# Causal attention on eight cores: two score buffers of two PSUM banks each, one exponential per four key tiles, the diagonal joined to the last unit

## The chip, the cores and the metric

The kernel runs on the 8 cores of one Trainium2 chip. Each pair of cores works on one of four sequences of 8192 rows; a core owns half of its sequence's rows. The cores exchange nothing. The time is that of the slowest core, in microseconds of device time, as the median of several runs.

## What is computed

One transformer block: a normalisation with a modulation, one wide projection, a gated spatial mixer, block-sparse attention, a merge, and a mixture of 32 experts. The part that matters here is the attention. Each of 8 heads of width 64 attends, for every query, to the block of 256 keys that holds it (causally) and to the three best of the earlier blocks:

```python
gate = jnp.einsum('bhtd,bhnd->bhtn', q, k_mean)          # a score of each block of 256 keys
_, sel = lax.top_k(jnp.where(past, gate, -jnp.inf), 3)
s_sel = jnp.einsum('hqd,hqnld->hqnl', q_blk, k_sel)      # the three selected blocks
s_own = jnp.einsum('hqd,hld->hqd', q_blk, k_own)         # the own block, causal
prob = jax.nn.softmax(jnp.concatenate([s_sel, s_own], axis=-1), axis=-1)
out = prob @ [v_sel, v_own]
```

The kernel computes the scores against all earlier keys and lets an additive term of -30000 remove the blocks that are not selected.

## The kernel before

A core runs its stages one after the other with a barrier between them: projections (0 to about 1345 us of the profiled execution), attention, merge and routing, the experts, and the final combination. The change touches the attention stage alone (lines 611 to 722).

In this stage the eight heads run one after the other. Of a head, `kta` holds the keys, 96 rows by 8192 columns (64 rows of the head and 32 one-hot rows that carry the -30000), `vsb` the values with a column of ones, which makes the row sums, and `qta` the queries. All three are doubled, and `load_head(h + 1)` loads the next head while head h is computed. The 4096 own query rows of a core are cut into 16 pairs of tiles (`NPAIR`), 256 rows each. Pair i needs 4i + 4 key tiles of 128 keys: 4i + 2 of them whole, two of them cut by the causal triangle.

The work is a list of items. `mk_gov` makes an item of two whole key tiles, `mk_diag` the item of the two diagonal tiles; pair i has 2i + 1 of the first and one of the second, so a head has 272 items and the stage 2176. An item has three parts. `qk` is two matmuls of a key tile with the 256 queries into `pS`, one PSUM bank of 512 columns, of which there are four. `post` is one exponential on ScalarE from `pS` to `pTt` (four buffers); in a diagonal item it covers 384 columns, and two multiplications with the triangle `tri_bf` follow, the first on VectorE, the second on GpSimd. `pv` is four matmuls (three in a diagonal item) of `pTt` with the values into two accumulators `pO`; after the diagonal item VectorE takes the reciprocal of the row sums and scales (lines 688 and 689).

The order is written out by hand (lines 706 to 718). With `LA = 3`, the `qk` of item n is issued before `post` and `pv` of item n - 3. Each engine runs its instructions in the order of the program. TensorE's order is therefore QK(n), PV(n-3), QK(n+1), PV(n-2) and so on, and QK(n) waits until exp(n-4) has read its bank.

Between the items stand transfers that belong to a later stage: `conv(u)` loads one of 96 expert matrices into `cv` (four buffers), converted to bf16, on GpSimd's queue, and stores it to `WB_d` on SP's queue. One is issued at every 22nd item. GpSimd's queue holds these loads and the second masks in the order of the program; a load into `cv` waits until the store from that buffer, four conversions earlier, is through. SP's queue holds the stores and the loads of `load_head`.

The helper `fw.op` sets the semaphores: it remembers each buffer's last writer and readers and puts waits ahead of an instruction. The engines other than TensorE wait also for their own earlier instruction where a buffer was written by it. In the profile all matmuls have line 237, the exponentials line 243, the masks line 252, transfers line 145.

Of the kernel before, what the change touches and what calls it, by code (L numbers as in the profile page):

```python
# [6 lines left out]
F32 = mybir.dt.float32  # L7
BF16 = mybir.dt.bfloat16
I32 = mybir.dt.int32
AF = mybir.ActivationFunctionType  # L10
ALU = mybir.AluOpType
# [158 lines left out]
def build(debug=False, upto=99):  # L170
# [54 lines left out]
    with ExitStack() as gs:  # L225
      try:
# [3 lines left out]
        def SB(st, name, shape, dt):  # L230
            return st.enter_context(nc.sbuf_tensor(name, list(shape), dt))

        def PS(st, name, shape, dt):
            return st.enter_context(nc.psum_tensor(name, list(shape), dt))

        def MM(o, lhsT, rhs, start=True, stop=True, r=(), w=(), sig=True):
            fw.op("pe", lambda e: e.matmul(o, lhsT=lhsT, rhs=rhs, start=start, stop=stop), r, w, sig)  # L237
# [4 lines left out]
        def ACT(o, i, func, r=(), w=(), **kw):  # L242
            fw.op("act", lambda e: e.activation(out=o, in_=i, func=func, **kw), r, w)  # L243
# [7 lines left out]
        def TT(eng, o, a, b, op, r=(), w=()):  # L251
            fw.op(eng, lambda e: e.tensor_tensor(out=o, in0=a, in1=b, op=op), r, w)  # L252
# [29 lines left out]
        tri_bf = SB(gs, "tri_bf", [128, 128], BF16); b_tri = Buf()  # L282
# [21 lines left out]
        with ExitStack() as ph:  # L304
# [18 lines left out]
            for n in range(12):  # L323
                q = n // 3
                p = pm[n % 2]; bp = b_pm[n % 2]
                c0 = (n % 3) * 512
                for kc in range(8):
                    MM(p[:, :], cT[:, kc, :], adaw[q % 2][:, kc, c0:c0 + 512], start=(kc == 0), stop=False,
                       r=[b_cT, b_adaw[q % 2]], w=[bp], sig=False)
# [281 lines left out]
        with ExitStack() as ph:  # L611
            kta = [SB(ph, "kta%d" % i, [96, 8192], BF16) for i in range(2)]; b_kta = [Buf(), Buf()]
            vsb = [SB(ph, "vsb%d" % i, [128, 64, 65], BF16) for i in range(2)]; b_vsb = [Buf(), Buf()]
            qta = [SB(ph, "qta%d" % i, [96, 4096], BF16) for i in range(2)]; b_qta = [Buf(), Buf()]
            pTt = [SB(ph, "pTt%d" % i, [128, 512], BF16) for i in range(4)]; b_pTt = [Buf() for _ in range(4)]
            rden = SB(ph, "rden", [128, 4], F32); b_rden = Buf()
            pS = [PS(ph, "pS%d" % i, [128, 512], F32) for i in range(4)]; b_pS = [PBuf() for _ in range(4)]
            pO = [PS(ph, "pO%d" % i, [128, 512], F32) for i in range(4)]; b_pO = [PBuf() for _ in range(4)]
            cv = [SB(ph, "cv%d" % i, [128, 4096], BF16) for i in range(4)]; b_cv = [Buf() for _ in range(4)]
            w_src = [w_gate.rearrange("e (p k) f -> e p (k f)", k=8), w_up.rearrange("e (p k) f -> e p (k f)", k=8),  # L620
                     w_down.rearrange("e (p k) f -> e p (k f)", k=4)]

            def conv(u):
                e_, m_ = u // 3, u % 3
                c_ = u % 4
                fw.dma("pool", cv[c_][:], w_src[m_][e_], writes=[b_cv[c_]])
                fw.dma("sp", WB_d[m_][e_ * 128:(e_ + 1) * 128, :], cv[c_][:], reads=[b_cv[c_]])

            for bfi in range(2):
                fw.dma("pool", kta[bfi][64:96, :], c_onehot, writes=[b_kta[bfi]])  # L630
                MEMSET("pool", vsb[bfi][:, :, 64:65], 1.0, w=[b_vsb[bfi]])

            def load_head(h):
                bfi = h % 2
                fw.dma("sp", kta[bfi][0:64, :], KT_d[h // 2, (h % 2) * 64:(h % 2) * 64 + 64, :], writes=[b_kta[bfi]])
                vv = V_d[:, h * 64:(h + 1) * 64].rearrange("(t p) d -> p t d", p=128)
                for t8_ in range(8):
                    fw.dma("sp", vsb[bfi][:, t8_ * 8:(t8_ + 1) * 8, 0:64], vv[:, t8_ * 8:(t8_ + 1) * 8, :], writes=[b_vsb[bfi]])
                fw.dma("sp", qta[bfi][:], QT_d[h], writes=[b_qta[bfi]])

            items = []

            def mk_gov(h, i, pr, s, O, bO, first0):
                bfi = h % 2
                K = kta[bfi]; V = vsb[bfi]; qs = qta[bfi][:, i * 256:(i + 1) * 256]
                rds = [b_kta[bfi], b_qta[bfi]]

                def qk():
                    for a in range(2):
                        kt = 2 * pr + a  # L650
                        MM(pS[s][:, a * 256:(a + 1) * 256], K[:, kt * 128:(kt + 1) * 128], qs, r=rds, w=[b_pS[s]], sig=(a == 1))

                def post():
                    ACT(pTt[s][:], pS[s][:, :], AF.Exp, r=[b_pS[s]], w=[b_pTt[s]])

                def pv():
                    for a in range(2):
                        kt = 2 * pr + a
                        for q in range(2):
                            MM(O[q][:, 0:65], pTt[s][:, a * 256 + q * 128:a * 256 + (q + 1) * 128], V[:, kt, :],  # L660
                               start=(first0 and a == 0), stop=False, r=[b_pTt[s], b_vsb[bfi]], w=[bO[q]], sig=False)
                return qk, post, pv

            def mk_diag(h, i, s, O, bO):
                bfi = h % 2
                K = kta[bfi]; V = vsb[bfi]; qs = qta[bfi][:, i * 256:(i + 1) * 256]
                rds = [b_kta[bfi], b_qta[bfi]]
                kt0 = 4 * i + 2

                def qk():  # L670
                    MM(pS[s][:, 0:256], K[:, kt0 * 128:(kt0 + 1) * 128], qs, r=rds, w=[b_pS[s]], sig=False)
                    MM(pS[s][:, 256:384], K[:, (kt0 + 1) * 128:(kt0 + 2) * 128], qs[:, 128:256], r=rds, w=[b_pS[s]])

                def post():
                    ACT(pTt[s][:, 0:384], pS[s][:, 0:384], AF.Exp, r=[b_pS[s]], w=[b_pTt[s]])
                    TT("dve", pTt[s][:, 0:128], pTt[s][:, 0:128], tri_bf[:], ALU.mult, r=[b_pTt[s], b_tri], w=[b_pTt[s]])
                    TT("pool", pTt[s][:, 256:384], pTt[s][:, 256:384], tri_bf[:], ALU.mult, r=[b_pTt[s], b_tri], w=[b_pTt[s]])

                def pv():
                    MM(O[0][:, 0:65], pTt[s][:, 0:128], V[:, kt0, :], start=False, stop=True,  # L680
                       r=[b_pTt[s], b_vsb[bfi]], w=[bO[0]])
                    MM(O[1][:, 0:65], pTt[s][:, 128:256], V[:, kt0, :], start=False, stop=False,
                       r=[b_pTt[s], b_vsb[bfi]], w=[bO[1]], sig=False)
                    MM(O[1][:, 0:65], pTt[s][:, 256:384], V[:, kt0 + 1, :], start=False, stop=True,
                       r=[b_pTt[s], b_vsb[bfi]], w=[bO[1]])
                    for q in range(2):
                        ot = 2 * i + q
                        fw.op("dve", lambda e, q=q: e.reciprocal(out=rden[:, q:q + 1], in_=O[q][:, 64:65]), [bO[q]], [b_rden])
                        TS("dve", attn[:, ot, h * 64:(h + 1) * 64], O[q][:, 0:64], rden[:, q:q + 1], None, ALU.mult,
                           r=[bO[q], b_rden], w=[b_attn[ot]])  # L690
                return qk, post, pv

            sc = 0
            oc = 0
            for h in range(8):
                for i in range(NPAIR):
                    O = [pO[(oc % 2) * 2 + q] for q in range(2)]
                    bO = [b_pO[(oc % 2) * 2 + q] for q in range(2)]
                    oc += 1
                    for pr in range(2 * i + 1):  # L700
                        it = mk_gov(h, i, pr, sc % 4, O, bO, pr == 0)
                        items.append((it, h if (i == 0 and pr == 0) else None))
                        sc += 1
                    items.append((mk_diag(h, i, sc % 4, O, bO), None))
                    sc += 1
            load_head(0)
            LA = 3
            for n in range(len(items) + LA):
                if n % 22 == 0 and n // 22 < 96:
                    conv(n // 22)  # L710
                if n < len(items):
                    items[n][0][0]()
                if n - LA >= 0:
                    (qk, post, pv), hstart = items[n - LA]
                    post()
                    pv()
                    if hstart is not None and hstart + 1 < 8:
                        load_head(hstart + 1)
            if debug:
                for ot in range(NOT):  # L720
                    fw.dma("sp", AT_d[ot * 128:(ot + 1) * 128, :], attn[:, ot, :], reads=[b_attn[ot]])
            fw.barrier()
# [473 lines left out]
```

How the kernel before makes its waits and increments, by code:

```python
    def _wait(self, eng, deps):  # L90
        for k, (sem, val) in deps.items():
            if eng.waited.get(k, 0) < val:
                eng.h.wait_ge(sem, val)
                eng.waited[k] = val
                eng.n_instr += 1
# [22 lines left out]
    def op(self, engname, fn, reads=(), writes=(), signal=True):  # L118
        eng = self.engs[engname]
        self._wait(eng, self._deps(eng, reads, writes))
        ins = fn(eng.h)
        eng.n_instr += 1
        if signal:
            ins.then_inc(eng.sem, 1)
            eng.cnt += 1
            ev = (eng.sem, eng.cnt)
            eng.pending = False
        else:
            ev = (eng.sem, eng.cnt + 1)
            eng.pending = True
        self._update(ev, reads, writes, engname)
# [1 line left out]
    def dma(self, qname, out, in_, reads=(), writes=(), indirect=None):  # L133
        eng = self.engs[qname]
        deps = self._deps(eng, reads, writes)
        ring = self.rings[qname]
        slot = ring[self.dma_i[qname] % len(ring)]
        self.dma_i[qname] += 1
        if slot[1] > 0:
            k = id(slot[0])
            if k not in deps or deps[k][1] < slot[1]:
                deps[k] = (slot[0], slot[1])
        self._wait(eng, deps)
        if indirect is None:
            ins = eng.h.dma_start(out=out, in_=in_)
        else:
            ins = eng.h.indirect_dma_start(out=out, in_=in_, **indirect)
        eng.n_instr += 1
        slot[1] += 16
        ins.then_inc(slot[0], 16)
        self._update((slot[0], slot[1]), reads, writes)
```

## Time and profile before

| | us |
|---|---|
| median of three runs | 4640.83 (4636.76 to 4643.37) |
| span of the profiled execution, slowest core | 4628.0 |
| spans of the eight cores | 4582.4 to 4628.0 |
| first exponential of the attention stage starts | 1417.2 |
| last exponential of the stage ends | 2614.1 |

The page of the profile gives the busy time of each engine over the whole span. The rows further below come from the page and from answers of the trace of the slowest core (core 7). Times in them are microseconds from the span's start; PE is TensorE's matmuls, PEld its weight loads, ACT ScalarE, DVE VectorE, POOL GpSimd. PEclk is the granted TensorE clock as a share of 2.4 GHz; it has two levels, 0.50 and 1.00.

### The profile page before, as it was taken

How to read it: one execution, taken by the hardware profiler on the slowest of the kernel's cores; microseconds unless marked ns; L12 is line 12 of the kernel's file. 1: busy time of each engine (PE TensorE's matmuls, PEld its weight loads, DVE VectorE, ACT ScalarE, POOL GpSimd, SP SyncE). 2: the span in 40 equal slices, each digit the busy share in tenths (PEclk: the TensorE clock that was granted, in tenths of full speed). 3: DMA queues.
4: the chain of work that ended last, by engine and by line, in shares of the span. 5: the costliest groups of instructions: out<-in, count | busy, mean ns of one | idle time of the engine just before them, and what ended most of it. 6: DMA issues, size and time to landing. Idle time of an engine off the chain costs nothing.

```text
span 4628.0 us, 81729 instructions; the slowest of 8 cores (4582.4 to 4628.0 us)
## 1 busy us (share of the span) xinstructions
PE 3170.1 (68%) x26420; PEld 1976.4 (43%) x26420; DVE 1465.0 (32%) x3316; ACT 1972.5 (43%) x3602; POOL 1031.2 (22%) x1084
## 2 busy tenths in 40 slices
PE   2388788888846988888888726666308888889700
PEld 0144444444423545455455313333206666667600
DVE  0255555655521111111011113334502222222266
ACT  0044444444426989889889601111102222222232
POOL 0133333333310000010001103333251112222244
PEclk8698999999978999999899867777559999999955
DMA  8522222222247899989888683343169999993487
GB/s 144 107 83 84 89 78 87 88 77 85 87 99 146 175 218 200 189 182 197 192 191 187 180 291 125 126 138 124 41 222 318 325 318 323 325 328 128 140 282 260
DMA packets 327296, 807.35 MB, mean 174 GB/s; under 512 B 154130, under 2 KB 162978, under 8 KB 281506
## 3 DMA queue, kind: packets, MB, share of 16 engines
q0 software_dynamic: 75040, 367.17, 33.1%
q1 hardware_dynamic: 220610, 351.06, 22.9%
q10 hardware_dynamic: 31232, 83.90, 5.8%
q8 instruction: 223, 3.65, 0.3%
q14 instruction: 191, 1.56, 0.1%
HBM read 663.71 MB, written 316.67 MB: 212 GB/s over the span
## 4 chain that ended last, share of the span: by engine, by line
PE 34%; DMA 27%; issue 11%; DVE 9%; POOL 6%; ACT 6%; SPq 3%; another core or an unknown queue 2%; ACTq 1%; DVEq 0%; POOLq 0%
DMA vsb<-V_d 8%; PE pP L237 7%; DMA xs<-XS_d 7%; PE pG L237 6%; PE pS L237 5%; PE pO L237 5%; PE pPc L237 4%; PE pY L237 4%; SPq L145 3%; DMA WB_d<-cv 2%; DMA yhi<-Y_d,idx_all 2%; DMA xt<-x_oth 2%; ACT pTt L243 2%; DVE kr L252 2%
## 5 line engine op out<-in xcount | busy, mean ns | idle before, releaser
L243 ACT ACTIVATE pTt<-pS 128x512 bf16<-128x512 f32 (+1 forms) x2176 | 1082.1, 691 | 114.8 <-PE pS L237 107.6
L237 PE MATMUL pS<-qta,kta 96*128 96x256 bf16 (+1 forms) x4352 | 847.1, 280 | 87.0 <-DMA qta<-QT_d 77.3
L237 PE MATMUL pO<-vsb,pTt 128*128 128x65 bf16 x8576 | 650.7, 196 | 165.3 <-POOL pTt L252 147.5
L237 PE MATMUL pP<-win,hT 128*128 128x512 bf16 x2816 | 682.6, 396 | 46.0 <-ACT hT L247 24.1
L237 PEld LDWEIGHTS pO<-vsb,pTt 128*128 128x128 bf16 x8576 | 470.6, 99 | 567.6 <-issue 511.7
L237 PEld LDWEIGHTS pP<-win,hT 128*128 128x128 bf16 x2816 | 277.5, 103 | 373.7 <-issue 112.7
L237 PEld LDWEIGHTS pS<-qta,kta 96*128 96x128 bf16 x4352 | 287.9, 100 | 90.3 <-issue 88.3
L252 DVE TENSOR_TENSOR pTt<-pTt,tri_bf 128x128 bf16<-128x128 bf16 x128 | 28.7, 224 | 896.7 <-ACT pTt L243 896.6
L237 PE MATMUL pY<-wd,hidT 128*128 128x512 bf16 x1024 | 268.1, 405 | 35.8 <-ACT xT L247 20.7
L252 POOL TENSOR_TENSOR pTt<-pTt,tri_bf 128x128 bf16<-128x128 bf16 x128 | 53.7, 420 | 998.3 <-DVE pTt L252 998.2
L237 PE MATMUL pG<-xT,wg 128*128 128x256 bf16 x2048 | 267.0, 274 | 3.3 <-DMA wg<-WB_d,widx 3.3
L237 PE MATMUL pG<-xT,wu 128*128 128x256 bf16 x2048 | 266.2, 273 | 1.5 <-DMA wu<-WB_d,widx 1.5
L247 ACT CAST h2b<-h 128x1024 bf16<-128x1024 f32 x32 | 33.5, 1045 | 531.9 <-POOL h L252 531.9
L243 ACT ACTIVATE sg<-pG 128x256 f32<-128x256 f32 x256 | 98.4, 384 | 373.6 <-PE pG L237 325.7
L240 PE MATMUL pH<-ident_f,h 128*128 128x128 f32 x256 | 62.1, 424 | 268.1 <-POOL h L252 268.1
L240 PE MATMUL pX<-ident_bf,xs 128*128 128x128 bf16 x1024 | 81.8, 239 | 228.5 <-DMA xs<-XS_d 228.4
L237 PEld LDWEIGHTS pG<-xT,wg 128*128 128x128 bf16 x2048 | 225.3, 113 | 18.4 <-issue 3.5
L237 PEld LDWEIGHTS pG<-xT,wu 128*128 128x128 bf16 x2048 | 224.8, 113 | 2.4 <-issue 1.9
L252 DVE TENSOR_TENSOR hidT<-sg,pG 128x256 bf16<-128x256 f32 x256 | 107.8, 421 | 352.7 <-ACT sg L243 341.6
L252 POOL TENSOR_TENSOR x<-t32b,xtc 128x1024 f32<-128x1024 f32 x32 | 94.7, 2958 | 423.7 <-DVE t32b L252 341.5
L240 PEld LDWEIGHTS pX<-ident_bf,xs 128*128 128x128 bf16 x1024 | 76.1, 150 | 235.8 <-issue 235.8
L252 POOL TENSOR_TENSOR hb<-t,mod 128x1024 bf16<-128x1024 f32 x64 | 150.0, 2344 | 107.9 <-DVE rtmp L252 104.7
(203 smaller groups left out, 4187.8 us busy)
## 6 DMA issues: line engine op xcount, KB each, us to landing
WB_d<-cv SPq DMA_DIRECT2D x96, 1024.0 KB
Y_d<-ysb SPq DMA_DIRECT2D x128, 512.0 KB
cv<-w_gate POOLq DMA_DIRECT2D x32, 1024.0 KB
cv<-w_up POOLq DMA_DIRECT2D x32, 1024.0 KB
cv<-w_down POOLq DMA_DIRECT2D x32, 1024.0 KB
XS_d<-zt SPq DMA_DIRECT2D x32, 1024.0 KB
xs<-XS_d ACTq DMA_DIRECT2D x64, 512.0 KB
xt<-x_oth POOLq DMA_DIRECT2D x32, 512.0 KB
```

What stands on the lines that cost most here:

```text
L145: ins = eng.h.dma_start(out=out, in_=in_)
L237: fw.op("pe", lambda e: e.matmul(o, lhsT=lhsT, rhs=rhs, start=start, stop=stop), r, w, sig)
L240: fw.op("pe", lambda e: e.transpose(out=o, in_=i, identity=ident), r, w, sig)
L243: fw.op("act", lambda e: e.activation(out=o, in_=i, func=func, **kw), r, w)
L247: fw.op("act", lambda e: e.copy(out=o, in_=i), r, w)
L252: fw.op(eng, lambda e: e.tensor_tensor(out=o, in0=a, in1=b, op=op), r, w)
```

## The change

The items become units of up to four key tiles. Pair i has i + 1 units. A unit that is not the last of its pair has four whole key tiles: four QK matmuls into a score buffer of 1024 columns (two banks), one exponential over 1024 columns, eight PV matmuls. The last unit of a pair has the two remaining whole tiles and the two diagonal ones: QK over 896 columns, one exponential over 896, two masks, both on VectorE, then seven PV matmuls, the reciprocals and the scaling. A head has 136 units and the stage 1088: 960 of 1024 columns and 128 of 896. There are two score buffers instead of four (the same four banks) and three buffers `pTt` of 1024 columns. `LA` becomes 1: QK(n) is issued before exp(n-1) and PV(n-1). The last PV matmul of a unit signals, where before only the last of a pair did. Conversions stand at every 11th unit.

```diff
-            pTt = [SB(ph, "pTt%d" % i, [128, 512], BF16) for i in range(4)]; b_pTt = [Buf() for _ in range(4)]
+            NPT = 3
+            pTt = [SB(ph, "pTt%d" % i, [128, 1024], BF16) for i in range(NPT)]; b_pTt = [Buf() for _ in range(NPT)]
-            pS = [PS(ph, "pS%d" % i, [128, 512], F32) for i in range(4)]; b_pS = [PBuf() for _ in range(4)]
+            pS = [PS(ph, "pS%d" % i, [128, 1024], F32) for i in range(2)]; b_pS = [PBuf() for _ in range(2)]
...
-            def mk_gov(h, i, pr, s, O, bO, first0):
+            def mk_unit(h, i, c, u, O, bO):
...
+                last = c == i
+                ps, bps = pS[u % 2], b_pS[u % 2]
+                pt, bpt = pTt[u % NPT], b_pTt[u % NPT]
+                nk = 2 if last else 4
+                kt0 = 4 * i + 2
                 def qk():
-                    for a in range(2):
-                        kt = 2 * pr + a
-                        MM(pS[s][:, a * 256:(a + 1) * 256], K[:, kt * 128:(kt + 1) * 128], qs, r=rds, w=[b_pS[s]], sig=(a == 1))
+                    for a in range(nk):
+                        kt = 4 * c + a
+                        MM(ps[:, a * 256:(a + 1) * 256], K[:, kt * 128:(kt + 1) * 128], qs, r=rds, w=[bps], sig=(a == 3))
+                    if last:
+                        MM(ps[:, 512:768], K[:, kt0 * 128:(kt0 + 1) * 128], qs, r=rds, w=[bps], sig=False)
+                        MM(ps[:, 768:896], K[:, (kt0 + 1) * 128:(kt0 + 2) * 128], qs[:, 128:256], r=rds, w=[bps])
                 def post():
-                    ACT(pTt[s][:], pS[s][:, :], AF.Exp, r=[b_pS[s]], w=[b_pTt[s]])
+                    n_ = 896 if last else 1024
+                    ACT(pt[:, 0:n_], ps[:, 0:n_], AF.Exp, r=[bps], w=[bpt])
+                    if last:
+                        TT("dve", pt[:, 512:640], pt[:, 512:640], tri_bf[:], ALU.mult, r=[bpt, b_tri], w=[bpt])
+                        TT("dve", pt[:, 768:896], pt[:, 768:896], tri_bf[:], ALU.mult, r=[bpt, b_tri], w=[bpt])
                 def pv():
-                    for a in range(2):
-                        kt = 2 * pr + a
+                    for a in range(nk):
                         for q in range(2):
-                            MM(O[q][:, 0:65], pTt[s][:, a * 256 + q * 128:a * 256 + (q + 1) * 128], V[:, kt, :],
-                               start=(first0 and a == 0), stop=False, r=[b_pTt[s], b_vsb[bfi]], w=[bO[q]], sig=False)
+                            MM(O[q][:, 0:65], pt[:, a * 256 + q * 128:a * 256 + (q + 1) * 128], V[:, 4 * c + a, :],
+                               start=(c == 0 and a == 0), stop=False, r=[bpt, b_vsb[bfi]], w=[bO[q]], sig=(not last and a == 3 and q == 1))
+                    if not last:
+                        return
+                    MM(O[0][:, 0:65], pt[:, 512:640], V[:, kt0, :], start=False, stop=True, r=[bpt, b_vsb[bfi]], w=[bO[0]])
+                    MM(O[1][:, 0:65], pt[:, 640:768], V[:, kt0, :], start=False, stop=False, r=[bpt, b_vsb[bfi]], w=[bO[1]], sig=False)
+                    MM(O[1][:, 0:65], pt[:, 768:896], V[:, kt0 + 1, :], start=False, stop=True, r=[bpt, b_vsb[bfi]], w=[bO[1]])
...
-            def mk_diag(h, i, s, O, bO):
...
-                    TT("pool", pTt[s][:, 256:384], pTt[s][:, 256:384], tri_bf[:], ALU.mult, r=[b_pTt[s], b_tri], w=[b_pTt[s]])
...
-            LA = 3
+            LA = 1
             for n in range(len(items) + LA):
-                if n % 22 == 0 and n // 22 < 96:
-                    conv(n // 22)
+                if n % 11 == 0 and n // 11 < 96:
+                    conv(n // 11)
```

## Rows read from the trace of the kernel before

**Rows 1.** The page: span; each engine's busy us (share of the span) and instructions.
```profile
span 4628.0 us, 81729 instructions; the slowest of 8 cores (4582.4 to 4628.0 us)
...
PE 3170.1 (68%) x26420; PEld 1976.4 (43%) x26420; DVE 1465.0 (32%) x3316; ACT 1972.5 (43%) x3602; POOL 1031.2 (22%) x1084
```

**Rows 2.** Windows, the attention stage: stretch, its length, engines' busy us (instructions), PEclk, DMA.
```profile
1417.00:2616.00 1199.00, 1023.39 (x12921) 618.60 (x12920) 142.81 (x638) 1082.29 (x2177) 109.39 (x223) 0.94 0.84 185
```

**Rows 3.** Groups of 1417 to 2616: shapes, count | busy, mean ns | idle before, releasers.
```profile
L243 ACT ACTIVATE pTt<-pS 128x512 bf16<-128x512 f32 x2048 | 1061.6, 694 | 105.5 <-PE pS L237 98.2 <-PE pO L237 1.5 <-ACT pTt L243 0.7
```

**Rows 4.** Timeline, ScalarE, steady stretch: start us, us, engine, instruction, count.
```profile
1702.37 13.33 ACT L243 ACTIVATE pTt<-pS 128x512 bf16<-128x512 f32 x27
```

**Rows 5.** Tile pTt, two single exponentials after an idle moment: duration ns min/median/max, starts.
```profile
L243 ACT ACTIVATE pTt<-pS x1: 597/597/597, 1686.9 to 1686.9; 128x512 bf16<-128x512 f32 x1
L243 ACT ACTIVATE pTt<-pS x1: 491/491/491, 1720.2 to 1720.2; 128x384 bf16<-128x384 f32 x1
```

**Rows 6.** Timeline, TensorE in the steady stretch.
```profile
1703.59 0.28 PE L237 MATMUL pO<-vsb,pTt 128*128 128x65 bf16 x4
...
1703.71 0.38 PE L237 MATMUL pS<-qta,kta 96*128 96x256 bf16 x2
...
1704.08 0.28 PE L237 MATMUL pO<-vsb,pTt 128*128 128x65 bf16 x4
```

**Rows 7.** Timeline around a diagonal item [idle before <-releaser].
```profile
1685.27 0.22 DVE L252 TENSOR_TENSOR pTt<-pTt,tri_bf 128x128 bf16<-128x128 bf16 x1 [11.19 <-ACT pTt L243]
1685.65 0.42 POOL L252 TENSOR_TENSOR pTt<-pTt,tri_bf 128x128 bf16<-128x128 bf16 x1 [12.29 <-DVE pTt L252]
1686.21 0.25 PE L237 MATMUL pO<-vsb,pTt 128*128 128x65 bf16 x3 [0.78 <-POOL pTt L252]
...
1686.34 0.38 PE L237 MATMUL pS<-qta,kta 96*128 96x256 bf16 x2
1686.58 0.17 DVE L688 RECIPROCAL rden<-pO 128x1 f32<-128x1 f32 x1 [1.08 <-PE pO L237]
...
1686.85 0.28 DVE L256 TENSOR_SCALAR attn<-pO,rden 128x64 bf16<-128x64 f32 x1
...
1687.07 0.29 PE L237 MATMUL pO<-vsb,pTt 128*128 128x65 bf16 x4
...
1687.41 0.29 PE L237 MATMUL pO<-vsb,pTt 128*128 128x65 bf16 x4
...
1688.12 0.28 PE L237 MATMUL pO<-vsb,pTt 128*128 128x65 bf16 x4
```

**Rows 8.** Waits of 1417 to 2616: who waited for whom: us, times, longest.
```profile
PE pO L237 <- POOL pTt L252: 147.5, 116, 14.8
```

**Rows 9.** Timeline, GpSimd and then TensorE, around a long wait.
```profile
1633.28 0.59 POOL L145 DMA_DIRECT2D cv<-w_down  x1 [19.06 <-DMA WB_d<-cv]
1633.90 0.44 POOL L252 TENSOR_TENSOR pTt<-pTt,tri_bf 128x128 bf16<-128x128 bf16 x1
...
1634.48 0.32 PE L237 MATMUL pO<-vsb,pTt 128*128 128x65 bf16 x3 [10.86 <-POOL pTt L252]
...
1635.02 0.43 PE L237 MATMUL pO<-vsb,pTt 128*128 128x65 bf16 x4
1635.26 0.62 PE L237 MATMUL pS<-qta,kta 96*128 96x256 bf16 x2
1635.67 0.43 PE L237 MATMUL pO<-vsb,pTt 128*128 128x65 bf16 x4
```

**Rows 10.** Timeline, ScalarE: runs of exponentials up to and after the diagonal of rows 7.
```profile
1679.63 5.54 ACT L243 ACTIVATE pTt<-pS 128x512 bf16<-128x512 f32 x11
...
1686.87 1.11 ACT L243 ACTIVATE pTt<-pS 128x512 bf16<-128x512 f32 x2 [0.23 <-PE pS L237]
```

**Rows 11.** Windows after the long wait and in the steady stretch; columns as in rows 2.
```profile
1634.50:1637.90 3.40, 3.40 (x34) 2.78 (x35) 0.90 (x4) 2.37 (x4) 0.59 (x1) 0.50 0.97 214
1702.00:1715.00 13.00, 12.96 (x168) 7.12 (x166) 0.59 (x3) 13.00 (x28) 0.00 (x0) 1.00 0.84 213
```

More of the change, by code:

```diff
@@ L646, in mk_gov @@
                 rds = [b_kta[bfi], b_qta[bfi]]
-                def qk():
-                    for a in range(2):
-                        kt = 2 * pr + a
-                        MM(pS[s][:, a * 256:(a + 1) * 256], K[:, kt * 128:(kt + 1) * 128], qs, r=rds, w=[b_pS[s]], sig=(a == 1))
-                def post():
-                    ACT(pTt[s][:], pS[s][:, :], AF.Exp, r=[b_pS[s]], w=[b_pTt[s]])
-                def pv():
-                    for a in range(2):
-                        kt = 2 * pr + a
-                        for q in range(2):
-                            MM(O[q][:, 0:65], pTt[s][:, a * 256 + q * 128:a * 256 + (q + 1) * 128], V[:, kt, :],
-                               start=(first0 and a == 0), stop=False, r=[b_pTt[s], b_vsb[bfi]], w=[bO[q]], sig=False)
@@ L662, in mk_gov @@
-                return qk, post, pv
-            def mk_diag(h, i, s, O, bO):
-                bfi = h % 2
-                K = kta[bfi]; V = vsb[bfi]; qs = qta[bfi][:, i * 256:(i + 1) * 256]
-                rds = [b_kta[bfi], b_qta[bfi]]
+                last = c == i
+                ps, bps = pS[u % 2], b_pS[u % 2]
+                pt, bpt = pTt[u % NPT], b_pTt[u % NPT]
+                nk = 2 if last else 4
                 kt0 = 4 * i + 2
                 def qk():
-                    MM(pS[s][:, 0:256], K[:, kt0 * 128:(kt0 + 1) * 128], qs, r=rds, w=[b_pS[s]], sig=False)
-                    MM(pS[s][:, 256:384], K[:, (kt0 + 1) * 128:(kt0 + 2) * 128], qs[:, 128:256], r=rds, w=[b_pS[s]])
-                def post():
-                    ACT(pTt[s][:, 0:384], pS[s][:, 0:384], AF.Exp, r=[b_pS[s]], w=[b_pTt[s]])
-                    TT("dve", pTt[s][:, 0:128], pTt[s][:, 0:128], tri_bf[:], ALU.mult, r=[b_pTt[s], b_tri], w=[b_pTt[s]])
-                    TT("pool", pTt[s][:, 256:384], pTt[s][:, 256:384], tri_bf[:], ALU.mult, r=[b_pTt[s], b_tri], w=[b_pTt[s]])
-                def pv():
[L680 to L685, printed above, removed]
@@ new lines, in pv @@
+                def pv():
+                    for a in range(nk):
+                        for q in range(2):
+                            MM(O[q][:, 0:65], pt[:, a * 256 + q * 128:a * 256 + (q + 1) * 128], V[:, 4 * c + a, :],
[5 more added lines that the diff above has]
+                    MM(O[1][:, 0:65], pt[:, 768:896], V[:, kt0 + 1, :], start=False, stop=True, r=[bpt, b_vsb[bfi]], w=[bO[1]])
@@ L691, in mk_diag @@
                 return qk, post, pv
-            sc = 0
+            u = 0
             oc = 0
@@ L699, in build @@
                     oc += 1
[L700 to L705, printed above, removed]
+                    for c in range(i + 1):
+                        items.append((mk_unit(h, i, c, u, O, bO), h if (i == 0 and c == 0) else None))
+                        u += 1
             load_head(0)
-            LA = 3
+            LA = 1
             for n in range(len(items) + LA):
-                if n % 22 == 0 and n // 22 < 96:
-                    conv(n // 22)
+                if n % 11 == 0 and n // 11 < 96:
+                    conv(n // 11)
                 if n < len(items):
```

## The prediction

> **What bounds the kernel now.** Read the page's engine lines first [rows 1]: no engine is busy throughout, so the attention stage must be looked at by itself. Its exponentials run from 1417 to 2614 us, some 1197 us of the 4628 us of the profiled execution. In the window of that stretch [rows 2] ScalarE is busy 1082 us of 1199 and TensorE 1023; VectorE and GpSimd hardly work. The groups of the stage say with what: 2048 exponentials over 512 columns [rows 3], and by the loops 128 over 384. Their mean duration, 694 ns, is not their price, since neighbours overlap: 27 of them in a row last 13.33 us [rows 4], the first 0.60 [rows 5], so 26 more cost 12.73, that is 0.49 us each. A diagonal one has 128 columns fewer (0.11 us, below), so 0.38. The stage's floor on ScalarE is 2048 x 0.49 + 128 x 0.38 = 1052 us; 145 of the 1197 us are bubbles. TensorE has room: in the steady stretch its period is also 0.49 us (1703.59 to 1704.08 [rows 6]), but where it catches up it goes at 0.34 (1687.07 to 1687.41 [rows 7]). So ScalarE sets the pace and TensorE waits for it.
>
> Where are the 145 us? At each diagonal TensorE waits for the mask on GpSimd: 147.5 us in 116 waits, the longest 14.8 [rows 8]. The common wait is 0.78 us (at 1686.21 [rows 7]); 116 x 0.78 = 90, so 57 us are the excess of a few long ones. [Rows 9] show one: GpSimd stood 19.06 us before a load into cv, until that buffer's store was through; the mask queued behind it started at 1633.90, and TensorE, idle for 10.86 us, went on at 1634.48. The other 88 us are the short bubbles (ScalarE's is 0.23 [rows 10]), the short pairs at each head's start, and stretches at half clock.
>
> **The change part by part.** *Fewer exponentials:* 1088 instead of 2176, the same columns. After an idle moment one of 512 columns lasts 597 ns and one of 384 lasts 491 [rows 5]: 106 ns for 128 columns, 0.83 ns a column. In a run, 490 less 512 x 0.83 leaves 66 ns that are fixed, so 1088 fewer would save 72 us if ScalarE stayed the bound; 1024 columns would cost 0.91 us in a run, 896 some 0.81. From idle, 1024 columns last 0.597 + 0.424 = 1.02 us. No row shows an exponential over two banks: two instructions from idle, 1.19, are the upper bound; nothing below 1.02, since the column rate is the same in both shapes. I take 1.02, nearest to the rows.
> The Trainium skill ("ScalarE: Activation LUTs", What ACT_TABLE_LOAD costs) says that an ACTIVATE takes 186 ns plus 0.833 ns a column and that neighbours overlap by about 93 ns. Its slope is that of the rows; by its figures the halved count would save 1088 x 93 = 101 us rather than 72 (an estimate from that page), and the loop below would be 0.02 us longer. The sum goes by the rows.
>
> *Two buffers instead of four, one unit ahead instead of three items:* this is the term that decides. TensorE's order becomes QK(n+1), PV(n), QK(n+2), PV(n+1). QK(n+2) needs the score buffer that exp(n) frees, and it stands behind PV(n), which needs exp(n) too. So from exp(n) to exp(n+2) one closed loop runs:
> - exp(n): 1.02 us.
> - ScalarE's end to PV's start: 0.14 (1686.87 + 1.11 = 1687.98 [rows 10], PV at 1688.12 [rows 7]).
> - Eight PV: four take 0.12 (1703.59 to 1703.71 [rows 6]), so 0.24. Four QK: two last 0.38 [rows 6]; one of two takes (0.34 - 0.12) / 2 = 0.11 of the catching-up period, so two more add 0.22: 0.60. Together 0.84.
> - QK's end to the exponential: 0.15 (1686.34 + 0.38 = 1686.72 [rows 7], exp at 1686.87 [rows 10]).
> Sum 2.15 for two units, 1.08 us a unit. ScalarE needs only 0.91 a unit and TensorE 0.68 (2 x 0.34): the loop is longer than both. Before, as many tiles took 2 x 0.49 = 0.98; there the loop (0.60 + 0.14 + 0.12 + 0.38 + 0.15 = 1.39) closed over four exponentials, 1.96 us, and had slack. 1088 x 1.08 = 1175 us. Last units are shorter: exp by 0.11, one PV (0.03), half a QK (0.06), 0.20 a loop or 0.10 a unit; 128 x 0.10 = 13 off, 1162.
>
> *Masks on VectorE.* From exp's end to the first mask 0.10 (1679.63 + 5.54 = 1685.17 [rows 10], mask at 1685.27 [rows 7]); mask 0.22; the next instruction of VectorE that needs the one before starts 0.10 after it (1686.58 + 0.17 to 1686.85 [rows 7]); mask 0.22; to TensorE 0.14, as above. Sum 0.78, called 0.80 for the roundings, where the chain over GpSimd took 1.04 (1685.17 to 1686.21). But now PV of the whole last unit waits, not that of the diagonal alone, and the loop has no slack: its own chain loses 0.80 - 0.14 = 0.66. The other chain could start its PV 1.08 + 0.14 = 1.22 after that exp's end, but TensorE is free only at 0.80 + 0.66 (its own work on a last unit) = 1.46: 0.24 late. Time grows by the mean of the two, 0.45, and by some 0.06, because the next two exponentials then come closer than 0.91 (1.08 + 0.24 - 0.52 = 0.80; half of 0.11). 128 x 0.51 = 65 us. If the second mask needn't wait for the first, 0.08 less each, 10 us. The reciprocals share VectorE with the masks as before; it worked 143 of 1199 us [rows 2].
>
> *GpSimd* issues transfers only. No compute stands behind them, so the 57 us of long stalls go; the sum is built without them. The conversions' issues stand at the same place (every 11 units for 22 items) and can now run ahead of compute; their stores share SP with the loads of the next head, as before, and those loads have a whole head's time. The stage's DMA share is 0.84 [rows 2]; a longer stage leaves more room, so I add nothing. Were that cover gone, a head would start late, as a long TensorE wait for vsb or qta.
>
> *The clock.* The stage's mean granted clock is 0.94 [rows 2]: 12% of it at 1.2 GHz. There eight PV take 0.48 (four 0.24, 1635.02 to 1635.26 [rows 9]), and of the period of 0.65 (to 1635.67) each QK has (0.65 - 0.24) / 2 = 0.205, so four last 0.62 + 0.41 = 1.03. The loop is 1.02 + 0.14 + 1.51 + 0.15 = 2.82, a unit 1.41, 0.33 more. Some of those 12% followed the long stalls; on the other side TensorE will pause more often. I keep 12%: 131 units x 0.33 = 43 us; bounds 0 and twice that, 86.
>
> **The sum.** 1162 + 65 + 43 = 1270 us against 1197: 73 more. The profiled execution would take 4701; the median of the runs, 4640.8, lies 13 us above its span, so **4714 us**. Its own range: down by 10 (mask) and 43 (clock), up by 43 (clock) and, for two banks at the price of two instructions, 1.19 - 1.02 = 0.17 a loop, 0.085 x 960 = 82 us: 4660 to 4800, as the last two hardly come together.
>
> **The rivals.**
> *The clock stays low for long.* After the idle TensorE of [rows 9] it was 0.50 from 1634.5 to 1637.9; in the steady stretch it was 1.00 throughout [rows 11]. No row shows a loop in which TensorE stops once in every unit for some 0.40 us (1.08 - 0.68). At 1.2 GHz for half of the units it is 544 x 0.33 = 180 us instead of 43: 4851. Against it: at that clock TensorE works 1.36 of each 1.41 us (2 x 0.65 and the drain), as it did in [rows 9] before the clock came back.
> The Trainium skill ("TensorE: Matmul & The Clock Gate", A second HAM failure mode: psum-queue depth-cycling) tells of a kernel that cycles through PSUM banks, pauses shortly between its groups of matmuls, and whose clock goes to and fro. That is this rival; the steady stretch at 1.00 [rows 11] speaks against it so far.
>
> *Faster: ScalarE stays the bound.* From 1.83 us downwards the loop no longer decides (two exponentials of 0.91); TensorE's answer would have to take 0.52 instead of 0.84, as if QK(n+2) came ahead of PV(n). Then 960 x 0.91 + 128 x 0.81 = 977, with 57 for the masks (0.45 each) and 43 for the clock 1077: 120 us less, 4521. For it: the long waits on GpSimd really go, and bubbles are 145 of 1197 us. Against it: every handover above repeats in the rows, and the matmuls run in the program's order.
>
> *It doesn't do what it says:* an exponential over two banks is priced like two. That is the upper bound above, 4714 + 82 = 4796.
>
> **How the numbers follow.** Forecast, with the third rival in its upper part, 0.74; low clock for long 0.12; ScalarE the bound 0.08; gains and losses cancel 0.06. The likeliest gives 4714; 4660 to 4800 holds the forecast and the milder third of the low clock. A measurement of this kernel can tell about 0.2% (9 us) from no change. Faster 0.08, the same 0.06, slower 0.86.
>
> **What would show it.** In the trace after: exponentials of 1024 columns, 1.02 us long, 1.08 from start to start, with an idle time before nearly each that TensorE's QK ends; TensorE waiting for exp in every unit; no wait for GpSimd ahead of PV; at last units PV some 0.66 later than otherwise. Starts 0.91 apart, back to back, would prove the loop wrong; 1.41 apart at a clock of 0.50 the first rival right; durations near 1.19 the third.

## The result and the profile after

The changed kernel takes 4728.96 us (median of 7 runs, 4712.5 to 4759.2), 1.0213 times the kernel before, with a 95% interval of 1.0159 to 1.0266: slower; whether by more than 2% the interval leaves open. The forecast was 4714 us, its range 4660 to 4800.

| | before | after |
|---|---|---|
| median of seven runs, us | 4636.8 | 4729.0 |
| attention stage, first exponential to the end of the last, us | 1179 to 1201, mean 1193 (8 cores) | 1268 to 1275, mean 1272 (cores 4 to 7) |

In the profiled execution after, the chip held back the clock of cores 0 to 3 (0.86 to 0.88 in the attention stage, against 0.94 to 0.95 on cores 4 to 7), so everything below is read from the other die; rows are those of core 5, whose span is 4701.0 us. The stage has become 79 us longer. The stages after it are the same on these four cores within the differences between cores. Ahead of it one thing has changed: from the projections' last matmul to the first exponential it takes 90 us in the mean, 75 before. The first lines are the kernel before (core 7), the others after (core 5):

```profile
1347.42 0.59 POOL L145 DMA_DIRECT2D cv<-w_gate  x1
1373.32 34.82 SPq L145 DMA_DIRECT2D vsb<-V_d  x8
...
1349.42 0.58 POOL L145 DMA_DIRECT2D cv<-w_gate  x1
1373.20 48.45 SPq L145 DMA_DIRECT2D vsb<-V_d  x8
```

Before, the first mask stood on GpSimd's queue behind the first load of a conversion, so one such load was under way while the first head was loaded. With no mask on the queue the first four go out at once, the fourth at 1349.42, and SP issues the eight loads of the first head's values over 48.45 us instead of 34.82. The experiments below agree: in every kernel with a mask on GpSimd (before, e2, e5, e8, e10) one such load is issued ahead of the first exponential and the mean is 73 to 75 us; in all others it is four, and 89 to 92. The stage as measured here starts with the first exponential, so these 15 us come on top of the 79: 94, near the 92 by which the medians differ.

The groups of the stage: shapes, count | busy us, mean ns | idle time before them and what ended it. They answer to [rows 3].

```profile
L243 ACT ACTIVATE pTt<-pS 128x1024 bf16<-128x1024 f32 x960 | 945.8, 1022 | 187.0 <-PE pS L237 176.7 <-DVE pTt L252 2.3 <-ACT pTt L243 1.2
...
L237 PE MATMUL pO<-vsb,pTt 128*128 128x65 bf16 x8569 | 460.3, 197 | 325.8 <-ACT pTt L243 196.1 <-DVE pTt L252 101.2 <-issue 0.5
```

An exponential over two banks lasts 1022 ns, the 1.02 us that were extrapolated. ScalarE now stands idle for 187 us ahead of them (105.5 before), nearly all of it waiting for QK. TensorE waits for the exponential (196 us) and for the masks on VectorE (101 us), and no longer for GpSimd, 147.5 us in [rows 8].

The loop itself, in the timeline of a steady stretch (start us, us, engine, instruction, count, idle time before and its releaser):

```profile
2107.28 1.94 ACT L243 ACTIVATE pTt<-pS 128x1024 bf16<-128x1024 f32 x2 [0.23 <-PE pS L237]
...
2108.45 0.41 PE L237 MATMUL pO<-vsb,pTt 128*128 128x65 bf16 x8 [0.41 <-ACT pTt L243]
2108.70 0.60 PE L237 MATMUL pS<-qta,kta 96*128 96x256 bf16 x4
...
2109.45 1.94 ACT L243 ACTIVATE pTt<-pS 128x1024 bf16<-128x1024 f32 x2 [0.23 <-PE pS L237]
```

The exponential from 2107.28 ends at 2108.30; PV starts at 2108.45, QK at 2108.70 and ends at 2109.30; the exponential after next starts at 2109.45. That is 2.17 us for two units (forecast 2.15), with 0.23 us idle on ScalarE in each round.

The last unit of a pair:

```profile
2111.56 1.99 ACT L243 ACTIVATE pTt<-pS 128x896 bf16<-128x896 f32 x2 [0.17 <-PE pS L237]
...
2112.58 0.55 DVE L252 TENSOR_TENSOR pTt<-pTt,tri_bf 128x128 bf16<-128x128 bf16 x2 [6.79 <-ACT pTt L243]
2113.28 0.38 PE L237 MATMUL pO<-vsb,pTt 128*128 128x65 bf16 x7 [0.90 <-DVE pTt L252]
...
2114.25 1.94 ACT L243 ACTIVATE pTt<-pS 128x1024 bf16<-128x1024 f32 x2 [0.70 <-PE pS L237]
```

Its exponential of 896 columns (mean 915 ns) ends at 2112.48, the two masks take 0.55, and PV starts 0.80 after the exponential's end, as forecast. ScalarE's bubble is 0.70 us here, where it was 0.23 in [rows 10].

The window of the stage (length, busy us of TensorE, its weight loads, VectorE, ScalarE, GpSimd, then granted clock, DMA share, GB/s), to be held against [rows 2]:

```profile
1430.50:2702.00 1271.50, 944.92 (x12913) 650.04 (x12913) 171.57 (x763) 1058.39 (x1089) 48.56 (x92) 0.95 0.77 171
```

The granted clock is 0.95, and ScalarE is busy 24 us less than before: fewer exponentials are cheaper, in a stage that ScalarE no longer paces.

### The profile page after: what moved, and what is told of

Read it like the earlier page. It is cut to its first block, busy times and chain, and to the rows that moved or that the text cites. A ratio compares the mean times of both kernels' runs of the same rounds, so it can differ in the third digit from the quotient of the medians.

```text
span 4744.9 us, 76999 instructions; the slowest of 8 cores (4669.3 to 4744.9 us)
## 1 busy us (share of the span) xinstructions
PE 3226.2 (68%) x26420; PEld 2070.1 (44%) x26420; DVE 1496.3 (32%) x3444; ACT 1953.9 (41%) x2514; POOL 973.3 (21%) x956
## 4 chain that ended last, share of the span: by engine, by line
PE 41%; ACT 15%; DMA 15%; issue 11%; DVE 8%; POOL 5%; SPq 3%; another core or an unknown queue 1%; ACTq 1%; DVEq 0%; POOLq 0%
PE pP L237 13%; ACT pTt L243 12%; DMA xs<-XS_d 7%; PE pG L237 6%; PE pS L237 6%; PE pO L237 5%; PE pPc L237 4%; PE pY L237 4%; SPq L145 2%; DMA yhi<-Y_d,idx_all 2%; POOL h L252 2%; PE pM L237 2%; DVE pTt L252 1%; DMA vsb<-V_d 1%
## 5 line engine op out<-in xcount | busy, mean ns | idle before, releaser
L243 ACT ACTIVATE pTt<-pS 128x1024 bf16<-128x1024 f32 (+1 forms) x1088 | 1060.4, 1010 | 237.0 <-PE pS L237 214.7
L237 PE MATMUL pS<-qta,kta 96*128 96x256 bf16 (+1 forms) x4352 | 731.1, 296 | 91.1 <-DMA qta<-QT_d 91.1
L237 PE MATMUL pP<-win,hT 128*128 128x512 bf16 x2816 | 759.2, 430 | 30.5 <-ACT hT L247 24.2
L237 PE MATMUL pO<-vsb,pTt 128*128 128x65 bf16 x8576 | 474.0, 201 | 303.9 <-ACT pTt L243 186.5
L237 PEld LDWEIGHTS pO<-vsb,pTt 128*128 128x128 bf16 x8576 | 370.3, 101 | 574.7 <-issue 566.6
L237 PEld LDWEIGHTS pP<-win,hT 128*128 128x128 bf16 x2816 | 295.5, 109 | 406.6 <-issue 323.5
L237 PEld LDWEIGHTS pS<-qta,kta 96*128 96x128 bf16 x4352 | 381.3, 105 | 139.2 <-issue 91.3
L252 DVE TENSOR_TENSOR pTt<-pTt,tri_bf 128x128 bf16<-128x128 bf16 x256 | 57.6, 225 | 1099.5 <-ACT pTt L243 1085.7
L237 PEld LDWEIGHTS pY<-wd,hidT 128*128 128x128 bf16 x1024 | 94.8, 103 | 185.4 <-issue 119.2
```

## The experiments

Stage means below are over the eight cores of each profiled execution, against 1272 after (cores 4 to 7) and 1193 before; ratios are to the kernel before, timed on the same chip. Where there is no ratio, the time is that of the profiled execution.

| kernel | stage, us | ratio to before | 95% interval |
|---|---|---|---|
| e1, QK ahead of PV | 1075 | 0.9824 | 0.9766 to 0.9881 |
| e9, the same again | 1075 | 0.9854 | 0.9811 to 0.9896 |
| e2, second mask on GpSimd | 1326 | 1.0300 | 1.0229 to 1.0370 |
| e3, no masks | 1201 | 1.0049 | 1.0012 to 1.0087 |
| e4, before with both masks on VectorE | 1112 | 0.9901 | 0.9867 to 0.9934 |
| e5, before with two buffers | 1935 | 5351 us | |
| e6, three score buffers | 1051 | 0.9833 | 0.9781 to 0.9885 |
| e7, two exponentials a unit | 1314 | 1.0262 | 1.0202 to 1.0321 |
| e8, e5 with the pause filled | 1631 | 5026 us | |
| e10, before again | 1183 | 4582 us | |

### e1 and e9: QK(n+2) ahead of PV(n)

```diff
-            LA = 1
+            LA = 2
...
+                if n - LA >= 0:
+                    items[n - LA][0][1]()
                 if n < len(items):
                     items[n][0][0]()
                 if n - LA >= 0:
                     (qk, post, pv), hstart = items[n - LA]
-                    post()
                     pv()
```

> The changed kernel with one difference: QK(n+2) is issued ahead of PV(n), right behind exp(n). Loop theory: the closed loop from exp(n) to exp(n+2) loses the eight PV (0.24 us) and becomes 1.02 + 0.14 + 0.60 + 0.15 = 1.91 us, 0.955 a unit, close to the 0.91 that the exponentials need; and the masks no longer stand ahead of QK(n+2), PV of a last unit ends some 1.01 us after its exp, before the 1.10 at which QK(n+3) could start, so they cost next to nothing. Stage 1088 x 0.955 - 13 + 20 to 40 for the clock = 1045 to 1065 us instead of 1272, kernel about 4510 (4480 to 4545). Rival, the exponential over two banks or the clock itself sets 1.08 a unit, whatever the order: stage 1250 to 1290, kernel about 4720.

Measured: stage 1069 to 1083 us, mean 1075, 197 less than after with the same instructions; kernel 4522.8 us. The loop theory stands, some 10 us above its stage's range; the rival (1250 to 1290) falls. The timeline of TensorE in a steady stretch (core 3):

```profile
1635.69 0.60 PE L237 MATMUL pS<-qta,kta 96*128 96x256 bf16 x4 [0.15 <-ACT pTt L243]
1636.12 0.41 PE L237 MATMUL pO<-vsb,pTt 128*128 128x65 bf16 x8
...
1637.61 0.60 PE L237 MATMUL pS<-qta,kta 96*128 96x256 bf16 x4 [0.15 <-ACT pTt L243]
```

QK now waits for the exponential and PV follows without a wait. From 1635.69 to 1637.61 it is 1.92 us for two units; the forecast was 1.91, the changed kernel's 2.17. The masks cost next to nothing in it: PV waited for VectorE 13 times, 14.8 us in all (the longest 1.9). Of the 197 us, 1088 x (1.085 - 0.96) = 136 are the loop; the other 61 are near what the masks cost (71, e3). This kernel beats both kernels and shares the first place here with e6, from which the intervals do not part it; a second measurement of it:

> The kernel of e1_qk_first again, on the chip and in the rounds of this call, to set its ratio to the kernel before with a narrower interval. Loop theory as before: stage about 1075 us against 1193, so 118 less, ratio about 0.975. Rival: a part of the stage's gain is given back by the stages behind it or by the transfers, ratio 0.985 or more.

Measured: stage 1075 again, ratio 0.9854. That is the rival's ratio (0.985 or more), and the interval leaves out the 0.975 of the loop theory's kernel time: 0.0146 of 4600 us are 67 us, while its stage is 118 us shorter than in the profiled execution before. Part of that gap is the execution before itself: against the second one (e10) the stage is 108 us shorter and the mean span of the cores 83. Of the 25 us between these, 14 lie ahead of the first exponential: the four early loads of conversions (see the result).

### e2: the second mask back on GpSimd

```diff
-                        TT("dve", pt[:, 768:896], pt[:, 768:896], tri_bf[:], ALU.mult, r=[bpt, b_tri], w=[bpt])
+                        TT("pool", pt[:, 768:896], pt[:, 768:896], tri_bf[:], ALU.mult, r=[bpt, b_tri], w=[bpt])
```

> The changed kernel with the second mask back on GpSimd. Mask theory: the chain from exp's end to PV of a last unit is 1.04 instead of 0.80 us, and since the loop has no slack all of it shows, 0.25 x 128 = 31 us; besides, the masks stand behind the loads into cv again, and the long waits return, 57 us as before: kernel about 4815 (stage 1360). Rival, the long waits were a matter of a stage whose transfers were pressed for time, and a longer stage has none: 31 us alone, kernel about 4760 (stage 1303). If the place of the mask were without effect: 4729.

Measured: 4747.7 us, ratio 1.0300, stage 1309 to 1349. The first expectation (4815, stage 1360) misses, the rival (4760, stage 1303) is the nearer. The waits on core 3 (who waited for whom: us, times, longest) and the window of the stage on core 5:

```profile
PE pO L237 <- POOL pTt L252: 130.1, 126, 2.6
```

```profile
1412.50:2721.00 1308.50, 952.38 (x12913) 659.58 (x12913) 142.94 (x635) 1056.37 (x1088) 108.83 (x222) 0.94 0.75 169
```

No mask came late: the longest wait for GpSimd is 2.6 us instead of 14.8 [rows 8], though masks and loads share its queue again. In the longer stage GpSimd waits for a store 5 times, 22.4 us (16 times and 147.5 us in the kernel before). So the move of the mask would not have been needed for that in the changed kernel. That it is the stage's length which removes the long waits, e5 and e8 below bear out: they are the kernel before, mask on GpSimd included, with stages of 1935 and 1631 us, and no mask wait on their core 3 is longer than 1.2 us. The 54 us that the stage grew in the mean are not all of the chain's making. The cores of this execution were granted different clocks, and the stage follows them: 1309 and 1314 us on cores 5 and 4 at 0.94 and 0.93, 1349 on core 7 at 0.85. On the first two, whose clock is near that of the changed kernel, it is 37 to 42 us longer, against the 31 of the rival's sum.

### e3: without the masks

```diff
-                    if last:
-                        TT("dve", pt[:, 512:640], pt[:, 512:640], tri_bf[:], ALU.mult, r=[bpt, b_tri], w=[bpt])
-                        TT("dve", pt[:, 768:896], pt[:, 768:896], tri_bf[:], ALU.mult, r=[bpt, b_tri], w=[bpt])
```

> The changed kernel without the two masks (the causal cut of the diagonal tiles is left out). Theory: PV of a last unit follows its exp after 0.14 us like all others, so 0.51 us of each of 128 pairs go, 65 us, and a little of the half-clock stretches with them: stage 1195 to 1210 us, kernel about 4660. All that is left is then the loop, 1.08 us a unit. Rival, the masks are hidden behind the other chain's exponential and the surplus over the loop is the clock alone: stage 1255 to 1275, kernel about 4725.

Measured: stage 1198 to 1208, mean 1201, inside the forecast 1195 to 1210; kernel 4639.7 us where 4660 was expected (ratio 1.0049). The masks cost the changed kernel 71 us (1272 - 1201; the forecast was 65 and a little clock), and the rival, that they are hidden, falls. With no masks left the stage is still as long as that of the kernel before, masks and all. What is left is the loop, 1088 x 1.085 - 13 = 1167 us, and 34 us besides. The half clock is not what they are, since the granted clock is 0.99 (core 3):

```profile
1427.00:2630.00 1203.00, 919.30 (x12913) 627.22 (x12913) 114.75 (x508) 1054.76 (x1089) 48.55 (x92) 0.99 0.80 181
```

### e4: the kernel before with both masks on VectorE

```diff
-                    TT("pool", pTt[s][:, 256:384], pTt[s][:, 256:384], tri_bf[:], ALU.mult, r=[b_pTt[s], b_tri], w=[b_pTt[s]])
+                    TT("dve", pTt[s][:, 256:384], pTt[s][:, 256:384], tri_bf[:], ALU.mult, r=[b_pTt[s], b_tri], w=[b_pTt[s]])
```

> The kernel before with one part of the change alone: the second mask on VectorE. Theory: the long waits of masks that are queued behind loads into cv go, 57 us, and the common chain is 0.24 us shorter, which closes most of the bubble of 0.23 to 0.33 us at each pair, 25 to 30 us: stage about 1112 us, kernel about 4553. Rival, the long waits come from late transfers as such and stay when the mask is elsewhere: 25 to 30 us alone, kernel about 4610.

Measured: stage 1100 to 1122, mean 1112, the forecast's figure, which is closer than two executions of one kernel agree (e10); kernel 4555.6 us (expected 4553), but against 4610 on this chip, a ratio of 0.9901. TensorE's waits for masks on core 3:

```profile
PE pO L237 <- DVE pTt L252: 66.4, 112, 1.6
```

On the same core the kernel before waited 135.6 us in 113 waits, the longest 19.8 (147.5 us on core 7 [rows 8]); the long ones are gone. In the kernel before the place of the mask is worth 81 us of the profiled stage, 71 against its second execution (e10), and by the timed ratio 46 us of the kernel (30 to 61 by the interval). Some 16 us of the difference are the four early loads, which this kernel has too: 91 us ahead of its first exponential, 75 before. The granted clock of the stage rose with it, from 0.94 to 0.97. So the change holds one part that gains and one that costs more.

### e5 and e8: the loop at half the size, and the clock

e5 takes two of the four one-bank buffers from the kernel before:

```diff
-            pS = [PS(ph, "pS%d" % i, [128, 512], F32) for i in range(4)]; b_pS = [PBuf() for _ in range(4)]
+            pS = [PS(ph, "pS%d" % i, [128, 512], F32) for i in range(2)]; b_pS = [PBuf() for _ in range(2)]
...
-            LA = 3
+            LA = 1
```

(and `pS[s % 2]` for `pS[s]`.)

> The kernel before with two score buffers of one bank instead of four and looking ahead by one item. It tests the loop at another size: 0.60 + 0.14 + 0.12 + 0.38 + 0.15 = 1.39 us over two items, 0.695 an item instead of 0.49: 2176 x 0.695 = 1512 us, 13 less for the diagonals, and 128 x 0.75 = 96 for the masks over GpSimd, whose chain of 1.04 has no cover: 1595 us, up to 1700 with more half clock; kernel 5035 to 5140. Rival, four one-bank buffers hid nothing that two would not, and it is the exponential over two banks that slowed the changed kernel: stage about 1200, kernel about 4640.

Measured: 1935 us, kernel 5351: slower by far than the forecast, and both theories miss. The window of the stage on core 3:

```profile
1404.00:3337.00 1933.00, 1582.24 (x12916) 785.70 (x12917) 142.93 (x635) 1282.87 (x2175) 108.82 (x222) 0.50 0.48 114
```

TensorE ran at 1.2 GHz for the whole stage. With the prices of that clock [rows 9] the loop adds up to 0.60 + 0.14 + 0.24 + 0.62 + 0.15 = 1.75 us for two items; the trace shows 1.70, since QK starts 0.19 after PV and not 0.24:

```profile
2000.56 1.24 ACT L243 ACTIVATE pTt<-pS 128x512 bf16<-128x512 f32 x2 [0.45 <-PE pS L237]
...
2002.26 1.25 ACT L243 ACTIVATE pTt<-pS 128x512 bf16<-128x512 f32 x2 [0.45 <-PE pS L237]
```

That is 0.85 an item and 1850 us for 2176; with the forecast's 96 for the masks and 13 off for the diagonals it makes 1933. So the loop theory held, at a clock that it had not foreseen. To show that it was the clock, e8 adds work to e5 in the pause in which TensorE waits:

```diff
+            pD = PS(ph, "pD", [128, 512], F32); b_pD = PBuf()
...
                 if n < len(items):
                     items[n][0][0]()
+                    if n > 0:
+                        for a in range(2):
+                            MM(pD[:, a * 256:(a + 1) * 256], ident_bf[:], wo[:, 0, a * 256:(a + 1) * 256], r=[b_identbf, b_wo], w=[b_pD], sig=False)
```

> The kernel of e5_before_two_buffers with more work: behind each QK two matmuls of 256 columns into a bank that nobody reads, so that TensorE has 0.22 us more to do at full clock in the pause of 0.35 in which it waits for the exponential. In e5 the granted clock was 0.50 in the whole stage, and its loop at that clock, 0.60 + 0.14 + 0.24 + 0.62 + 0.15 = 1.75 us over two items, is what was measured: 2176 x 0.875 = 1904 of 1935 us. Clock theory: with the pause filled the clock is granted at 1.00 for most of the stage, the loop is 1.39 us again, 0.695 an item, and the stage comes to about 1595 (1560 to 1700) in spite of the added work; kernel about 5010. Rival, the pace is set by the loop's own waits whatever the clock, or the clock stays at 0.50: with the fill TensorE then has 0.65 + 0.43 = 1.07 us an item, stage about 2350, kernel about 5780; or no change, 1935.

Measured: stage 1628 to 1635, kernel 5026. With 4350 matmuls more the stage is 304 us shorter:

```profile
1384.50:3012.00 1627.50, 1422.87 (x17264) 978.08 (x17265) 142.86 (x635) 1256.31 (x2176) 108.85 (x222) 1.00 0.58 136
```

The granted clock is 1.00, and the loop is back at its forecast, as two neighbouring rows of ScalarE show, 1.40 us from 2011.36 to 2012.76:

```profile
2011.36 1.00 ACT L243 ACTIVATE pTt<-pS 128x512 bf16<-128x512 f32 x2 [0.31 <-PE pS L237]
...
2012.76 0.60 ACT L243 ACTIVATE pTt<-pS 128x512 bf16<-128x512 f32 x1 [0.40 <-PE pS L237]
```

So two buffers of one bank cost the kernel before 438 us even at full clock (1631 against 1193, with the added matmuls in it), and 304 more at half clock.

### e6: three score buffers

```diff
-            pS = [PS(ph, "pS%d" % i, [128, 1024], F32) for i in range(2)]; b_pS = [PBuf() for _ in range(2)]
-            pO = [PS(ph, "pO%d" % i, [128, 512], F32) for i in range(4)]; b_pO = [PBuf() for _ in range(4)]
+            pS = [PS(ph, "pS%d" % i, [128, 1024], F32) for i in range(3)]; b_pS = [PBuf() for _ in range(3)]
+            pO = [PS(ph, "pO%d" % i, [128, 512], F32) for i in range(2)]; b_pO = [PBuf() for _ in range(2)]
...
+                    if c == 0:
+                        MM(O[2][:, 0:256], zz[:, 0:128], zz[:, :], start=True, stop=False, r=[b_zz], w=[bO[0]], sig=False)
...
-            LA = 1
+            LA = 2
```

> The changed kernel, its order of QK ahead of exp and PV kept, with a third score buffer of two banks and looking ahead by two units. The banks come from the accumulators: both halves of a pair share one bank, which a zero matmul opens (0.1 us of TensorE at each pair). Loop theory: the loop of 2.15 us now closes over three units, 0.72 each, so the exponentials set the pace: 960 x 0.91 + 128 x 0.81 = 982 us; slack of 3 x 0.91 - 2.15 = 0.58 nearly takes the masks' 0.66, 10 to 20 us are left of them; 20 to 40 for the clock and the short pairs: stage 1015 to 1045, kernel about 4480. Rival, not the number of buffers but the place of PV ahead of QK, or the transfers (the share was 0.89 in the stage of e1_qk_first), sets the pace: stage no shorter than its 1075, kernel 4520 or more.

(A fourth buffer `pTt` goes with it.) Measured: stage 1034 to 1067, mean 1051, which is 6 above the forecast's range, 221 less than after and below e1's 1075: a third buffer, in the order of the change, opens the loop too. In a steady stretch of core 3 ScalarE has no gap, eight exponentials in 7.37 us (1.02 and seven at 0.91):

```profile
2269.00 7.37 ACT L243 ACTIVATE pTt<-pS 128x1024 bf16<-128x1024 f32 x8
```

But the kernel takes 4546 us, a ratio of 0.9833 and no better than e1, where 4480 was expected. The rest went to the transfers; the rival had the kernel's time so, though not the stage's. On core 3 TensorE waited 10.5 us for the last head's load, and SP's last stores ran past the stage's end at 2467, so that the next stage's first transfers started at 2516:

```profile
2454.99 51.71 SPq L145 DMA_DIRECT2D WB_d<-cv  x7
2516.05 7.13 SPq L145 DMA_DIRECT2D XS_d<-zt  x4
```

From the end of the attention to the experts' first matmul it takes 860 to 887 us here, 833 to 872 in e1 and e9; the means are 874 and 844. So the 24 us by which e6's stage is shorter than e1's came back behind it, while the conversions' transfers landed.

### e7: two exponentials a unit

```diff
-                    ACT(pt[:, 0:n_], ps[:, 0:n_], AF.Exp, r=[bps], w=[bpt])
+                    ACT(pt[:, 0:512], ps[:, 0:512], AF.Exp, r=[bps], w=[bpt])
+                    ACT(pt[:, 512:n_], ps[:, 512:n_], AF.Exp, r=[bps], w=[bpt2])
```

> The changed kernel with each exponential cut in two of one bank each; PV waits for both. It prices the joined exponential. Loop theory: two from idle take 0.597 + 0.490 = 1.087 instead of 1.02 us, the loop grows by 0.066, a unit by half of that, 1088 x 0.033 = 36 us: stage about 1308 us against 1272, kernel about 36 above the changed one. Rival, each exponential has its full price as in a stage that ScalarE bounds: 72 us, stage 1344. Other rival, ScalarE has idle time and the cut costs nothing: 1272.

Measured: stage 1309 to 1320, mean 1314, 42 us more than after; 36 was expected by the loop, 72 by the full price, 0 by the other rival. (The timed ratios, 1.0262 and 1.0213, have overlapping intervals and don't part the two kernels; the 42 us rest on the profiled stages.) Joining two exponentials saves their fixed part once in a loop that spans two units, so half of it.

### e10: the kernel before again

> The kernel before, unchanged, for a second trace of it. The kernels with a shorter stage gained less by their timed ratios (e1: 65 to 85 us, e4: 54) than their stages are shorter than that of the profiled execution before (118 and 81). If the profiled execution before was one with many long waits for GpSimd, this one shows fewer of them (under 40 us of excess instead of 57) and a stage of 1150 to 1180 us. Rival: its stage is again 1185 to 1200, and the difference was given back in the other stages.

Measured: span 4580.5 us, 47 below that of the first profiled execution; stage 1177 to 1188, mean 1183, 10 below. TensorE's waits for GpSimd on core 3 are 135.4 us in 116, so 45 of excess by the same count; the first execution had 135.6 in 113 on that core. In the mean of the eight cores they are 128 us against 135 in the first.

Neither expectation is met: the stage lies between, and most of the 47 us are in the other stages (from the attention's end to the experts 834 to 844 us against 834 to 859). In the mean of the cores the first profiled execution was 8 us longer ahead of the attention, 10 in it, 8 from there to the experts and 12 after. That and the 15 us ahead of the stage, which e1, e4 and e9 all pay, explain most of why their ratios are smaller than their stages' gains: against this execution e4's 71 and e1's 108 us of stage become 55 and 93, inside the intervals of their ratios (30 to 61, 55 to 108); e9's 93 is 6 above its own.

## Why the prediction was right

- **The loop decides.** Forecast 2.15 us over two units, measured 2.17; every handover stood as read (0.15 to PV, 0.15 to the exponential, PV and QK 0.85 together). e1 shortened the loop by PV and the stage followed, 1.92 a round; e6 let it close over three units and it was gone; e8 shows it at half the size, 1.40 for a forecast of 1.39, and e5 the same loop at half clock. Four tests of one sum.
- **The price of an exponential over two banks.** Extrapolated from 384 and 512 columns, 1.02 us; 1022 ns. The upper bound, two instructions, and with it the third rival are out (e7, which issues two, is 42 us longer).
- **The masks.** Chain 0.80 as forecast; 65 us forecast, 71 by e3, which includes what the clock gave back.
- **GpSimd.** That the 57 us of long waits go was right for the stage; the reason given, that no compute stands behind the loads, was only one of two sufficient ones. By e2, e5 and e8 a longer stage removes them with the mask still on GpSimd; by e4 the moved mask alone does in the kernel before. The 57 were those of core 7; by the same count the mean of the cores is 47.
- **The clock, and some luck.** Forecast 43 us, from 12% of the units at 1.2 GHz; the granted 0.95 says 10% of the time. What that cost is not shown apart, and e3 says that the term was too large: with the masks out the granted clock was 0.99, and the stage still 39 us above the 1162 of the loop. The loop's 2.17 for 2.15 explains some 5 of them, half clock some 4 (an estimate: 1.2% of 1088 units at 0.33 us); 30 us stand in no term of the sum, and where they come from is open. Masks and clock together then cost 71 us over e3, where 65 + 43 were forecast. A term that was too large covered one that was left out; that the sum came so near, 1270 for 1272, is luck. The first rival was out in this kernel, but e5 shows that it was no idle one: there it took the whole stage. Its chance of 0.12 rested on no row for a loop with a stop in each round; the boundary between the two cases was not known, and isn't now.
- **The transfers.** Nothing was added for them, and in the stage the share did fall, from 0.84 to 0.77. But the conversions' loads, which the prediction saw run ahead of compute, ran into the first head's load: 15 us ahead of the stage, a term put at nothing.
- **The sum.** The stage was forecast 73 us longer and is 79 longer in the profiled executions. The ratio of the timed runs says 99 for the kernel (74 to 123 by the interval), which the 79 of the stage and the 15 ahead of it, 94, meet. That is no closer than executions of one kernel agree (37 us apart in the mean of the cores, e10).

## What to carry to other kernels

Where an engine paces a pipeline, add up the closed loop through its buffers, with every handover, and divide by the number of buffers: half as many buffers of double size leave the memory the same, halve the number of units in flight, and keep the handovers, so the loop can overtake the engine. If it does, what helps first is the order within the loop (e1: only what frees and refills the buffer stays in it, here 197 us of stage for the place of one call and one more step of lookahead), then a further buffer. Undo a bundled change part by part: here the mask's move gained 71 to 81 us of stage in the kernel before, and the joined exponential some 42 in the loop, beneath a net loss. And when a queue is freed, ask what it will now start earlier: here four loads instead of one, 15 us of the first head.

## What the runs showed of the hardware that was not expected

TensorE stayed at a granted clock of 0.50 through 1935 us of e5, in which it stopped for the exponential 906 times, 228 us in all on core 3 and never longer than 1.9, and was granted 1.00 through 1628 us of e8, where 4350 useless matmuls filled that stop: more work, 304 us less. The changed kernel stopped for it 454 times, 196 us in all; there the clock was 0.95 of full in the mean of the stage and 1.00 in a steady stretch (2106 to 2112 us), with 0.41 us of waiting in each round of 2.17. The Trainium skill ("TensorE: Matmul & The Clock Gate", A second HAM failure mode: psum-queue depth-cycling) tells of a clock that goes to and fro with short pauses between groups of matmuls; e5's did not go to and fro, it stayed down.
